# Router scores taken before the norm, experts marked by replacement, low rows on GpSimd

## The diff under test

With y the row that enters the norm, m its mean, s the reciprocal of its deviation, g and b the norm's gain and offset, and W the router, the scores of norm(y) are s * (y @ (gW) - m * sum(gW)) + sum(bW). The change computes them so. GpSimd scales the router by g, and by g and b for the sums; a matmul with ones makes the sums; TensorE transposes res ahead of the norm, for the first token tile within the output product; VectorE makes the negated logits with the mean and the deviation. The normalised rows go from res to x_tok without overwriting res. Instead of indices and comparisons with them, the best value is replaced in place by a mark (match_replace), and the choice is read from the marks. GpSimd makes tok_low and the residual multiple of the tokens, which VectorE made before. The maximum load of an expert goes to a bank of its own, behind the slots. ScalarE's high rows are made one whole tile at a time. The gain rows are loaded with four more transfers, and the filler matmuls are 5 and 1 instead of 1, 4 and 2.

```diff
+                  "sums", "q00", "q01", "q10", "q11", "krT", "kn0", "kn1", "v0", "v1", "qT0", "qT1", "qT2", "qT3"]:
+            job(l, n, bank=(banks.at + 2) % 8 if n == "sums" else None)
...
+        job(l, "most", bank=4)
...
-                    sp.wait_ge(sem("res_ready"), name[0] + 1)
-                    sp.wait_ge(sem("tok_low"), 3 * (name[0] + 1))
+                    sp.wait_ge(sem("res_ready"), NT * (name[0] + 1))
+                    sp.wait_ge(sem("tok_low"), NT * (name[0] + 1))
...
+            def scale_router(l):
+
+                for i in range(2):
+                    by = norm_gain[l][i].unsqueeze(2).to_broadcast([P, KD, E])
+                    nc.gpsimd.tensor_tensor(router_both[:, :, i, :], router[:, :, :], by, ALU.mult).then_inc(sem("router_both"), 1)
+                pool.wait_ge(sem("router_both"), 2 * l + 2)
+                by = norm_gain[l][0].unsqueeze(2).to_broadcast([P, KD, E])
+                nc.gpsimd.tensor_tensor(router[:, :, :], router[:, :, :], by, ALU.mult).then_inc(sem("router_scaled"), 1)
+
+            def scaled_tokens(l):
+
+                def scaled(t):
+                    for g in range(2):
+                        produced(pool, (l, f"yxT{t}{g}"))
+                    nc.gpsimd.tensor_scalar(res[:, t, :], x_tok[:, t, :], ALPHA, None, ALU.mult).then_inc(sem("res_ready"), 1)
+
+                pool.wait_ge(sem("ln_done"), 4 * l + 1)
+                scaled(0)
+                pool.wait_ge(sem("ln_done"), 4 * l + 2)
+                for t in range(NT):
+                    pool.wait_ge(sem("tok_high"), NT * l + t + 1)
+                    nc.gpsimd.tensor_tensor(grouped(tok_low, t), spread(x_tok, t), grouped(tok_high, t).bitcast(F32), ALU.subtract).then_inc(sem("tok_low"), 1)
+                scaled(1)
+
+            pool.wait_ge(sem("router_in"), 48)
+            evacuated(pool, (0, "gains"))
+            scale_router(0)
...
+            scaled_tokens(0)
             norm_rows(2, io["ln1_g"][1], io["ln1_b"][1])
+            pool.dma_start(router[:, :, :], io["router_w"].rearrange("(k p) n -> p k n", p=P)).then_inc(sem("router_in"), 16)
+            pool.wait_ge(sem("router_in"), 64)
+            scale_router(1)
             normalise(1, 2 * HEADS, A["prob"])
+            scaled_tokens(1)
...
-            def high_rows(t, half=slice(0, 2)):
-                copy(grouped(tok_high, t)[:, half], spread(x_tok, t)[:, half]).then_inc(sem("tok_high"), 1)
+            def high_rows(l, t):
+                act.wait_ge(sem("ln_done"), 4 * l + t + 1)
+                copy(grouped(tok_high, t), spread(x_tok, t)).then_inc(sem("tok_high"), 1)
 
             def norm_and_transposed(l):
 
@@ -835,13 +873,11 @@
                 std_of(2 * l, 0)
                 half(0, 0)
                 half(0, 1)
-                std_of(2 * l, 1)
-                act.wait_ge(sem("ln_done"), 4 * l + 1)
-                high_rows(0, slice(0, 1))
-                nc.scalar.activation(loaded_table[:, :], eps[:, 0:1], ACT.Sigmoid)
+                high_rows(l, 0)
                 half(1, 0)
                 half(1, 1)
-                high_rows(0, slice(1, 2))
+                std_of(2 * l, 1)
+                nc.scalar.activation(loaded_table[:, :], eps[:, 0:1], ACT.Sigmoid)
...
+                b = produced(act, (l, "sums"))
+                drained(copy(router_sums[:, :, :], b[:, 0:2 * E].rearrange("p (i e) -> p i e", i=2)), (l, "sums"))
...
-                b = produced(act, (l, "logit"))
-                drained(nc.scalar.activation(aff[:, :, :], b[:, 0:NT * E].rearrange("p (t e) -> p t e", t=NT), ACT.Sigmoid), (l, "logit"))
-                act.wait_ge(sem("ln_done"), 4 * l + 2)
-                high_rows(1)
+                act.wait_ge(sem("logits_ready"), l + 1)
+                nc.scalar.activation(aff[:, :, :], logits[:, :, :], ACT.Sigmoid, scale=-1.0).then_inc(sem("aff_ready"), 1)
+                high_rows(l, 1)
...
+                routed = l < DEPTH and y == "y"
...
-                    link(V.scalar_tensor_tensor(res[:, t, :], res[:, t, :], ln_mv[:, t, 0:1], ln_gb[:, 0, :], ALU.subtract, ALU.mult))
+                    scaled = x_tok if routed else res
+                    link(V.scalar_tensor_tensor(scaled[:, t, :], res[:, t, :], ln_mv[:, t, 0:1], ln_gb[:, 0, :], ALU.subtract, ALU.mult))
                     dve.wait_ge(sem("ln_root"), 2 * k + t + 1)
                     link(V.reciprocal(ln_std[:, t:t + 1], ln_std[:, t:t + 1]))
+                    if routed and t:
+                        negated_logits(l)
                     for h, ready in enumerate(("ln_half", "ln_done")):
                         cols = slice(512 * h, 512 * (h + 1))
-                        V.scalar_tensor_tensor(x_tok[:, t, cols], res[:, t, cols], ln_std[:, t:t + 1], ln_gb[:, 1, cols], ALU.mult, ALU.add)\
+                        V.scalar_tensor_tensor(x_tok[:, t, cols], scaled[:, t, cols], ln_std[:, t:t + 1], ln_gb[:, 1, cols], ALU.mult, ALU.add)\
                             .then_inc(sem(ready), 1)
+
+            def negated_logits(l):
+
+                b = produced(dve, (l, "logit"))
+                for t in range(NT):
+                    last = V.scalar_tensor_tensor(logits[:, t, :], router_sums[:, 0, :], ln_mv[:, t, 0:1], b[:, E * t:E * (t + 1)], ALU.mult, ALU.subtract)
+                drained(last, (l, "logit"))
+                evacuated(dve, (l, "logit"))
+                for t in range(NT):
+                    last = V.scalar_tensor_tensor(logits[:, t, :], logits[:, t, :], ln_std[:, t:t + 1], router_sums[:, 1, :], ALU.mult, ALU.subtract)
+                last.then_inc(sem("logits_ready"), 1)
...
-            def low_rows_of_tokens(l, t, half=slice(0, 2)):
-
-                dve.wait_ge(sem("tok_high"), 3 * l + (3 if t else half.stop))
-                V.tensor_tensor(grouped(tok_low, t)[:, half], spread(x_tok, t)[:, half], grouped(tok_high, t)[:, half].bitcast(F32), ALU.subtract)\
-                    .then_inc(sem("tok_low"), 1)
-
             def route(l):
 
                 if l == 0:
-                    dve.wait_ge(sem("router_in"), 80)
-                    dve.wait_ge(sem("pool_set2"), 1)
-                dve.wait_ge(sem("ln_done"), 4 * l + 2)
-                V.tensor_scalar(res[:, :, :], x_tok[:, :, :], ALPHA, None, ALU.mult).then_inc(sem("res_ready"), 1)
-                low_rows_of_tokens(l, 0, slice(0, 1))
-                evacuated(dve, (l, "logit"))
+                    dve.wait_ge(sem("router_in"), 48)
+                    dve.wait_ge(sem("pool_set2"), 2)
+                dve.wait_ge(sem("aff_ready"), l + 1)
                 link(V.tensor_tensor(biased[:, :, :], aff[:, :, :], rbias[:, :].unsqueeze(1).to_broadcast([P, NT, E]), ALU.add))
                 v = biased[:, :, :].rearrange("p t (g k) -> p (t g) k", g=GROUPS)
 
@@ -1395,51 +1438,44 @@
                 link(V.tensor_tensor(pairs2[:, :, 5:6], v[:, :, 0:1], v[:, :, 3:4], ALU.add))
                 link(V.tensor_reduce(gscore[:, :, 0:GROUPS], pairs2[:, :, :].rearrange("p (t g) k -> p t g k", t=NT), AX.X, ALU.max))
 
-                def argmax(src, n):
+                def mark_best(src, n):
                     for t in range(NT):
                         last = V.max(best[:, t, :], src[:, t, :])
                     link(last)
+                    link(V.tensor_copy(only[:, n - 1, :, 0:n], best[:, :, 0:n]))
                     for t in range(NT):
-                        last = V.max_index(besti[:, t, :], best[:, t, :], src[:, t, :])
+                        last = V.match_replace(src[:, t, :], only[:, n - 1, t, :], src[:, t, :], PICKED)
                     link(last)
-                    link(V.tensor_copy(bestf[:, :, 0:n], besti[:, :, 0:n]))
-
-                argmax(gscore, 1)
-                for t in range(NT):
-                    last = V.tensor_scalar(chosen[:, t, :], gidx[:, :], bestf[:, t, 0:1], 1.0, ALU.is_equal, ALU.subtract)
-                link(last)
-                link(V.scalar_tensor_tensor(biased[:, :, :], chosen[:, :, :], -NEG, biased[:, :, :], ALU.mult, ALU.add))
-                argmax(biased, 2)
-                for t in range(NT):
-                    last = V.tensor_scalar(gates[:, t, :], eidx[:, :], bestf[:, t, 0:1], None, ALU.is_equal)
-                link(last)
-                for t in range(NT):
-                    last = V.scalar_tensor_tensor(chosen[:, t, :], eidx[:, :], bestf[:, t, 1:2], gates[:, t, :], ALU.is_equal, ALU.add)
-                last.then_inc(sem("chosen_ready"), 1)
+
+                mark_best(gscore, 1)
+                link(V.tensor_scalar(penalty[:, :, :], gscore[:, :, 0:GROUPS], PICKED / 2, NEG, ALU.is_ge, ALU.mult))
+                by_group = penalty[:, :, :].rearrange("p t g -> p (t g)").unsqueeze(2).to_broadcast([P, NT * GROUPS, EPG])
+                link(V.tensor_tensor(v, v, by_group, ALU.add))
+                mark_best(biased, 2)
+                V.tensor_scalar(chosen[:, :, :], biased[:, :, :], PICKED / 2, None, ALU.is_lt).then_inc(sem("chosen_ready"), 1)
```

(140 more changed lines are left out.)

## The program it belongs to

```python
for l in range(DEPTH):                       # DEPTH = 2
    mix = hybrid_mixer(x, w_in[l], ...)
    x = layer_norm(ALPHA * x + mix, ln1_g[l], ln1_b[l])
    ffn = grouped_moe(x, router_w, router_bias, w_gate[l], w_up[l], w_down[l])
    x = layer_norm(ALPHA * x + ffn, ln2_g[l], ln2_b[l])

def grouped_moe(h, router_w, router_bias, w_gate, w_up, w_down):
    aff = sigmoid(xt @ router_w)                              # 256 tokens x 16 experts
    biased = aff + router_bias
    group_score = sum of the 2 best of each of 4 groups of 4 experts
    g_sel = argmax(group_score)
    e_idx = top 2 of biased within g_sel
    wts = aff[e_idx] / sum(aff[e_idx])
    out = sum over the chosen e of  wts * (silu(xt @ w_gate[e]) * (xt @ w_up[e])) @ w_down[e]
```

## Baseline

| | |
|---|---|
| time, median of 3 | 1380.42 us (1379.06 to 1381.1) |
| profiled execution: time, span | 1381.08 us, 1379.3 us |
| granted TensorE clock, mean of the span | 0.981 of full speed |
| busy: PE, DVE, ACT, POOL | 95%, 56%, 41%, 8% of the span |
| chain that ended last: PE, DVE, DMA | 70%, 14%, 7% |
| layer 0: experts begin, layer 1: experts begin | 148.85 us, 508.31 us |

### One profiled run, no edit

How to read it: one execution, slowest core, us unless ns; L and a number is a source line. 1 busy time by engine, 2 the same in 40 slices (tenths; PEclk the granted TensorE clock), 3 DMA queues, 4 the chain that set the end, 5 groups by cost and what they waited for, 6 DMA issues and landing times.

```text
span 1379.3 us, 20721 instructions
## 1 busy us (share of the span) xinstructions
PE 1309.4 (95%) x8104; PEld 975.9 (71%) x8104; DVE 776.9 (56%) x1462; ACT 563.9 (41%) x1012; POOL 109.4 (8%) x130
## 2 busy tenths in 40 slices
PE   7989999999899999999989999999999988999997
PEld 7867444444686764344339988899998876999985
DVE  3976312112578651112145799877775676577766
ACT  4563211211446431111124335276654473466552
POOL 1030000000001200000002362000000011000000
PEclk9999999999999989999998999999999999999999
DMA  9338899999744579999997437685756520656630
GB/s 304 134 149 331 352 421 421 421 421 421 244 151 183 217 289 423 421 421 421 421 384 233 147 102 116 153 272 183 243 213 209 182 70 1 214 183 198 245 136 31
DMA packets 130072, 347.64 MB, mean 252 GB/s; under 512 B 10277, under 2 KB 86331, under 8 KB 105412
## 3 DMA queue, kind: packets, MB, share of 16 engines
q1 hardware_dynamic: 125232, 332.29, 63.9%
q0 software_dynamic: 3888, 13.55, 4.3%
q10 hardware_dynamic: 868, 0.63, 0.1%
HBM read 342.25 MB, written 4.19 MB: 251 GB/s over the span
## 4 chain that ended last, share of the span: by engine, by line
PE 70%; DVE 14%; DMA 7%; SPq 4%; ACT 2%; issue 2%; POOL 0%; DVEq 0%; ACTq 0%
PE bank L2032 12%; PE bank L1857 9%; PE bank L1858 8%; PE bank L1859 8%; PE bank L2043 6%; SPq L664 4%; DMA slot<-in_w_up 4%; PE bank L2366 3%; PE bank L2370 3%; PE bank L2368 3%; DMA slot<-in_ffn_w_in 2%; PE bank L1742 2%; PE bank L1808 2%; PE bank L1869 1%; DVE ln_stats L1190 1%
## 5 line engine op out<-in xcount | busy, mean ns | idle before, releaser
L1857 PE MATMUL bank<-x_high,w_high 128*128 128x256 f32 x1040 | 295.7, 284 | 0.0
L1858 PE MATMUL bank<-x_low,w_high 128*128 128x256 f32 x1040 | 294.4, 283 | 0.0
L1859 PE MATMUL bank<-x_high,w_low 128*128 128x256 f32 x1040 | 294.3, 283 | 0.0
L793 ACT ACTIVATE w_high<-slot 128x1024 fp32r<-128x1024 f32 x214 | 215.6, 1054 | 178.5 <-PE bank L1859 78.9
L2032 PE MATMUL bank<-slot,arena 128*64 128x512 f32 x976 | 223.0, 592 | 1.6 <-DMA slot<-in_w_up 1.6
L1857 PEld LDWEIGHTS bank<-x_high,w_high 128*128 128x128 f32 x1040 | 199.7, 192 | 1.8 <-issue 1.7
L1858 PEld LDWEIGHTS bank<-x_low,w_high 128*128 128x128 f32 x1040 | 199.8, 192 | 0.1
L1859 PEld LDWEIGHTS bank<-x_high,w_low 128*128 128x128 f32 x1040 | 199.7, 192 | 0.0
L2032 PEld LDWEIGHTS bank<-slot,arena 128*64 128x64 f32 x976 | 73.3, 137 | 142.5 <-issue 142.3
L1635 DVE TENSOR_TENSOR w_low<-slot,w_high 128x1024 fp32r<-128x1024 f32 x88 | 104.0, 1222 | 58.2 <-ACT w_high L793 58.2
L1456 DVE TENSOR_TENSOR arena<-arena,bank 128x512 f32<-128x512 f32 x16 | 11.0, 688 | 200.9 <-PE bank L2032 200.9
(11 more groups left out here) (345 smaller groups left out, 2196.9 us busy)
## 6 DMA issues: line engine op xcount, KB each, us to landing
slot<-in_w_gate SPq DMA_DIRECT2D x62, 1024.0 KB, 19.6
slot<-in_w_up SPq DMA_DIRECT2D x60, 1024.0 KB, 19.0
slot<-in_w_down SPq DMA_DIRECT2D x60, 1024.0 KB, 18.7
slot<-in_ffn_w_in SPq DMA_DIRECT2D x44, 1024.0 KB, 7.5
slot<-in_ffn_w_out SPq DMA_DIRECT2D x22, 1024.0 KB, 5.0
slot<-in_hgrn_w_in SPq DMA_DIRECT2D x16, 1024.0 KB, 6.7
slot<-in_w_in SPq DMA_DIRECT2D x10, 1024.0 KB, 9.8
slot<-in_w_o SPq DMA_DIRECT2D x8, 1024.0 KB, 4.9
```

Of the source, the lines that this page charges most:

```text
L793: return nc.scalar.activation(dst, src, ACT.Copy)
L1857: mm(dst, high[:, k, :], x_high[:, k, :], start=(k == 0), stop=False)
L1858: mm(dst, high[:, k, :], x_low[:, k, :], start=False, stop=False)
L1859: last = mm(dst, low[:, k, :], x_high[:, k, :], start=False, stop=(k == KD - 1))
```

## On the chip

The kernel now needs 0.79% more time.

The changed kernel takes 1390.7 us (median of 4, 1389.82 to 1390.99) against 1379.74 us before (median of 4, 1377.94 to 1381.1): the ratio is 1.0079, with a 95% interval of 1.0062 to 1.0097. It is slower by about 11 us where a gain of about 7 us was forecast, and lies above the forecast range. The profiled execution took 1390.69 us, its span is 1388.9 us.

What follows compares the result with a forecast made beforehand. VectorE's chain was taken to bound the stretch from mixer to experts, then the weight stream. About 3.4 us in layer 0 plus 3 to 4 in layer 1 gave about 7 us: 1373.5 us, range 1369.5 to 1378.5.

Steps and rivals of the forecast that it cites:

- GpSimd's price: Layer 0, low rows on GpSimd: 1.5 us per 512 columns, two tiles 6.0 us, ending one microsecond behind the slots.
- the other side: GpSimd slower beside VectorE, 3 us late, TensorE's clock falling in layer 0: about 3 us lost, 1384 us; chance slower 0.08.
- The router ahead of the norm: Layer 0, before the choice: transposing rows before the norm adds the bias near 135.7 instead of 137.22, 1.5 us won.
- the sum: Layer 0's terms from normalised rows to experts: experts start near 145.3 instead of 148.78, about 3.4 us earlier.
- The choice by replacement: Layer 0, choosing experts on VectorE: saves about five steps of 0.2 us.
- The order of the token products: Layer 0, behind the low rows: some 3.5 us of token products left before experts start near 145.3.
- The weight stream: After experts start: 0.70 busy in 150 to 160 us; its idle 3 us takes nearly all of layer 0's gain.

## Review

### Why the prediction was wrong

**The step that failed.** The prediction moved the low rows of the tokens to GpSimd at 1.5 us per 512 columns, let them run from 135.7 to 141.7 us while VectorE chose the experts in steps of about 0.2 us, and so placed the slots at 140.7 us. (It counted from the low rows behind the first slots, at 144.18 us; the first slot rows themselves began at 143.51 us.) With the change they began at 146.00 us. GpSimd's price was right: 2.86 us per tile of 1,024 columns. What was wrong is that both engines were priced alone and then laid side by side. VectorE's additions of 24 and of 8 columns took 2.87 and 2.82 us, as long as the subtraction of GpSimd beside them, where they had taken 0.18 and 0.17 us. With the two copies of the choice (0.46 and 0.58 us instead of 0.17) VectorE lost 6.0 us in layer 0, more than the change takes off it.

**The main cause.** GpSimd's work in the stretch where VectorE chooses the experts costs the time. With the low rows alone put back on VectorE the kernel took 1382.6 us instead of 1390.7, against 1379.7 before: 8 of the 11 us. With the residual multiple put back too, GpSimd had nothing to do there, all steps of VectorE were at 0.16 to 0.19 us again where they had been held up, and it took 1381.3 us, against 1379.1 before as measured beside it; that this second step gained something is not clear of noise. With the same GpSimd instructions (both subtractions and the second tile's residual multiple) moved behind the choice the steps were short as well, but TensorE then waited 3.5 and 2.4 us for the low rows and the time was 1391.0 us. So the low rows are no free work in either place: beside the choice they stop VectorE, behind it they stand in the chain.

**A stated rule, and where it stops.** The Trainium skill, "SBUF — State Buffer", section "Who interferes with whom", states that a VectorE instruction with two inputs in SBUF contends with a GpSimd instruction that reads SBUF. The trace agrees, with the 2.87 us above. Where it speaks of VectorE's two-port modes, that section of the Trainium skill also says that whoever issues first gets the shared ports for its whole instruction. That fits the two-input subtraction. It does not fit GpSimd's one-input multiply: in a kernel that multiplied one tensor by zero in the place of the subtraction (1387.5 us), an addition of two SBUF tensors took 2.02 us and the next one 0.17 us while that multiply still ran, and in the changed kernel one took 0.19 us beside the residual multiple. In the kernel with that multiply VectorE still lost 5.2 us, so the loss does not hang on GpSimd's second input.

**The clock.** The prediction named a fall of TensorE's clock in layer 0 only in its sentence for the other side. In the changed kernel TensorE was empty for 7.1 us before the choice came, and its granted clock was 0.50 from 144 to 150 us, where the kernel before kept 1.00. From the first slot rows to the experts took 7.77 us instead of 5.34. With more filler products the clock stood at 1.00 there and the stretch took 4.88 us, but VectorE was held up as before and the time was 1389.6 us: a second cost, about 2.9 us in layer 0, and not the main cause. That it follows from the held-up additions alone is not shown. With the low rows back on VectorE, TensorE was empty for only 2.7 us, its clock was 0.50 from 142 to 148 us all the same, and the stretch took 8.0 us; and with more filler products the clock was 0.50 from 134 to 138 us though TensorE had been busy without a gap. The prediction's other side had been put at GpSimd being 3 us late; it was VectorE that was late.

**The router ahead of the norm.** It was to bring the addition of the bias 1.5 us forward. Measured from VectorE's first read of an output bank it came at 14.1 instead of 14.8 us: 0.7 us. The early transposes held up the last bank by 0.4 us, as expected, but VectorE also waited 1.2 us for the last router products, which the sum did not have. In layer 1 the same step came at 14.5 instead of 16.7 us, 2.2 us earlier.

**The choice by replacement.** It was to save five steps, 1.0 us, and nearly did. With GpSimd idle and the low rows in their old place on VectorE, the stretch from the addition of the bias to the first slot rows took 5.4 instead of 6.3 us: 0.9 us.

**The order of the token products.** The sum left 3.5 us of products behind the low rows. Before, the products that don't need the second tile's low rows ran first, for all four banks; now those of one bank do, and 29 of 32 wait. With all of GpSimd's work back on VectorE the stretch from the first slot rows to the experts took 7.7 us instead of 5.3, with a wait of 1.2 us for those low rows and part of it at about half clock (0.54 from 144 to 146 us). It took back what the two points above had won; how much of it the order alone costs is not shown.

**The weight stream.** That the stream has room and passes a shift of the experts on was right, with the sign turned. The first reload after the start of the experts was issued at 157.40 instead of 152.47 us, the stream was 0.13 busy instead of 0.70 from 150 to 160 us, and the last weights of the layer landed 4.8 us later (at 342.6 instead of 337.8 us).

**What stays open.** Without any GpSimd work here the kernel is still 0.17% (0.07 to 0.27%) slower than before. The order of the products and the clock could account for it, but no run took them apart, and the trace of that kernel is of its shortest execution. With the change the routing stretches of the two layers grew by 6.6 and 2.0 us. In layer 1 the clock was already at 0.50 from 492 to 500 us before the change; that fits the smaller loss there, but no run tests it. Some 2.6 us of the longer span lie outside these stretches (the span grew by 9.6 us, and the first output bank came 1.7 us earlier), and no experiment looked at them.

### What to carry to other kernels

Before work goes from VectorE to an idle GpSimd, list what VectorE does in the same microseconds: if it adds or compares tensors from SBUF there, its small steps can last as long as GpSimd's large instruction, and a chain of 0.2 us steps then pays the large instruction's length again and again (twice in each layer here). GpSimd's busy share of 8% says nothing about it. When a step on the chain is held up, look also at what an emptied TensorE does next: here its clock fell to 0.50, and filler products that kept it at 1.00 made the next stretch 2.9 us shorter, though the whole kernel was not clearly faster for it (1389.6 against 1390.7 us).

### What the runs showed of the hardware

- VectorE and GpSimd held each other up in both directions. GpSimd's subtractions held up additions of VectorE (2.82 instead of 0.17 us); with GpSimd placed beside the writing of the slot rows, these took 5.14 instead of 2.50 us and GpSimd itself 6.95 instead of 5.72 us.
- Not every instruction was held up: beside GpSimd's multiplies the best-eight search, the replacement by match and the reductions kept their 0.15 to 0.25 us, and the norm's statistics their 0.7 us.
- GpSimd's multiply of one tensor did not hold VectorE for its whole length: in one stretch of 7.4 us of it, steps of VectorE took 2.02, 1.00 and 1.51 us, with others of 0.15 to 0.25 us between them.
- GpSimd's multiply of one tensor by a constant was no cheaper than its subtraction of two: 2.77 against 2.86 us for 1,024 columns. VectorE multiplied both tiles (2,048 columns) in 1.23 us, so that this move traded 1.2 us for 5.5 us.
